# Batching the masked products and transposes of an RWKV-7 chunk over two and four chunks in a hybrid trunk kernel

### What does this kernel compute?

```python
def step(s, inp):
    r_t, w_t, k_t, v_t, kk_t, a_t = inp
    sa = jnp.einsum('bhvk,bhk->bhv', s, -kk_t)
    s = (s * w_t[:, :, None, :] + sa[..., None] * (kk_t * a_t)[:, :, None, :]
         + v_t[..., None] * k_t[:, :, None, :])
    return s, jnp.einsum('bhvk,bhk->bhv', s, r_t)
```

### What was edited?

The first step of a group went chunk by chunk: three banks for each chunk, each bank read by VectorE (multiply by a mask) and then by ScalarE (copy of the transposes), and a `yield` after each chunk. Now it goes by pairs of chunks, with four banks for a pair: two hold masked products alone and are read by one VectorE instruction each, one holds four transposes of 128 columns and is read by two ScalarE instructions, and one holds four more and is read by one. The third kind of masked product moves into a second loop, four chunks to a bank and to a VectorE instruction. The masks are broadcast over the chunks. The matmuls are the same ones. There are 4 + 2 `yield`s in place of 8.

```diff
-                for c in range(NCHB):
-                    ak = (uid, "AR", q, c)
+                def bc2(m, n):
+                    return m.unsqueeze(1).to_broadcast([C2, n, m.shape[1]])
+
+                for c0 in range(0, NCHB, 2):
+                    cs = (c0, c0 + 1)
+                    rk = [(uid, "BK", c) for c in cs] + [(uid, "AR", q, c) for c in cs]
                     bk, bkey = nextbank()
-                    P.add("pe", lambda e: e.matmul(bk[0:C2, 0:2 * C2], lhsT=BK_pad[:, c, 0:C2], rhs=ARq[:, c, :], start=True, stop=True),
-                          reads=[(uid, "BK", c), ak], writes=[bkey])
-                    P.add("pe", lambda e: e.matmul(bk[0:C2, 2 * C2:300], lhsT=Bh_pad[:, c, :], rhs=ident_bf, start=True, stop=True),
-                          reads=[(uid, "Bh", c), "identbf"], writes=[bkey])
-                    P.add("dve", lambda e: e.tensor_tensor(out=NRB[0:C2, c, 0:2 * C2], in0=bk[0:C2, 0:2 * C2], in1=mask1[:, 0:2 * C2], op=ALU.mult),
-                          reads=[bkey, "consts"], writes=[(uid, "NRBm", c)])
-                    P.add("act", lambda e: e.activation(out=NRB[0:C2, c, 2 * C2:300], in_=bk[0:C2, 2 * C2:300], func=AF.Copy),
-                          reads=[bkey], writes=[(uid, "NRBt", c)])
+                    for j, c in enumerate(cs):
+                        P.add("pe", lambda e: e.matmul(bk[0:C2, j * 2 * C2:(j + 1) * 2 * C2], lhsT=BK_pad[:, c, 0:C2], rhs=ARq[:, c, :], start=True, stop=True),
+                              reads=rk, writes=[bkey])
+                    P.add("dve", lambda e: e.tensor_tensor(out=NRB[0:C2, c0:c0 + 2, 0:2 * C2], in0=bk[0:C2, 0:4 * C2].rearrange("p (c x) -> p c x", x=2 * C2),
+                                                           in1=bc2(mask1, 2), op=ALU.mult),
+                          reads=[bkey, "consts"], writes=[(uid, "NRBm", c) for c in cs])
...
                     bk3, bkey3 = nextbank()
-                    P.add("pe", lambda e: e.matmul(bk3[0:C2, 0:C2], lhsT=BK_pad[:, c, C2:2 * C2], rhs=ARq[:, c, C2:2 * C2], start=True, stop=True),
-                          reads=[(uid, "BK", c), ak], writes=[bkey3])
-                    P.add("pe", lambda e: e.matmul(bk3[0:C2, C2:C2 + 128], lhsT=Kh_pad[:, c, :], rhs=ident_bf, start=True, stop=True),
-                          reads=[(uid, "Kh", c), "identbf"], writes=[bkey3])
-                    P.add("pe", lambda e: e.matmul(bk3[0:C2, C2 + 128:342], lhsT=V_pad[:, c, :], rhs=ident_bf, start=True, stop=True),
-                          reads=[(uid, "Vp", c), "identbf"], writes=[bkey3])
-                    P.add("dve", lambda e: e.tensor_tensor(out=RKV[0:C2, q, c, 0:C2], in0=bk3[0:C2, 0:C2], in1=mask2[:, 0:C2], op=ALU.mult),
-                          reads=[bkey3, "consts"], writes=[(uid, "RKVm", q, c)])
-                    P.add("act", lambda e: e.activation(out=RKV[0:C2, q, c, C2:342], in_=bk3[0:C2, C2:342], func=AF.Copy),
-                          reads=[bkey3], writes=[(uid, "RKVt", q, c)])
+                    for j, c in enumerate(cs):
+                        P.add("pe", lambda e: e.matmul(bk3[0:C2, j * 128:(j + 1) * 128], lhsT=Bh_pad[:, c, :], rhs=ident_bf, start=True, stop=True),
+                              reads=[(uid, "Bh", c), "identbf"], writes=[bkey3])
+                        P.add("pe", lambda e: e.matmul(bk3[0:C2, 256 + j * 128:256 + (j + 1) * 128], lhsT=ARq[:, c, 0:C2], rhs=ident_bf, start=True, stop=True),
+                              reads=[(uid, "AR", q, c), "identbf"], writes=[bkey3])
+                    P.add("act", lambda e: e.activation(out=NRB[0:C2, c0:c0 + 2, 2 * C2:300], in_=bk3[0:C2, 0:256].rearrange("p (c x) -> p c x", x=128), func=AF.Copy),
+                          reads=[bkey3], writes=[(uid, "NRBt", c) for c in cs])
+                    P.add("act", lambda e: e.activation(out=NTY[0:C2, c0:c0 + 2, 2 * C2:300], in_=bk3[0:C2, 256:512].rearrange("p (c x) -> p c x", x=128), func=AF.Copy),
+                          reads=[bkey3], writes=[(uid, "NTYt", c) for c in cs])
+                    bk4, bkey4 = nextbank()
...
+                    P.add("act", lambda e: e.activation(out=RKV[0:C2, q, c0:c0 + 2, C2:342], in_=bk4[0:C2, 0:512].rearrange("p (c x) -> p c x", x=256), func=AF.Copy),
+                          reads=[bkey4], writes=[(uid, "RKVt", q, c) for c in cs])
+                    yield
+                for c0 in range(0, NCHB, 4):
+                    bk5, bkey5 = nextbank()
+                    for j in range(4):
+                        c = c0 + j
+                        P.add("pe", lambda e: e.matmul(bk5[0:C2, j * C2:(j + 1) * C2], lhsT=BK_pad[:, c, C2:2 * C2], rhs=ARq[:, c, C2:2 * C2], start=True, stop=True),
+                              reads=[(uid, "BK", c), (uid, "AR", q, c)], writes=[bkey5])
+                    P.add("dve", lambda e: e.tensor_tensor(out=RKV[0:C2, q, c0:c0 + 4, 0:C2], in0=bk5[0:C2, 0:4 * C2].rearrange("p (c x) -> p c x", x=C2),
+                                                           in1=bc2(mask2, 4), op=ALU.mult),
+                          reads=[bkey5, "consts"], writes=[(uid, "RKVm", q, c0 + j) for j in range(4)])
                     yield
                 ev_A[g].done = True
```

More of the change, by code:

```diff
@@ L949, in chunk_thread @@
                 ARq = AR_pad[:, q]
-                for c in range(NCHB):
-                    ak = (uid, "AR", q, c)
-                    bk, bkey = nextbank()
-                    P.add("pe", lambda e: e.matmul(bk[0:C2, 0:2 * C2], lhsT=BK_pad[:, c, 0:C2], rhs=ARq[:, c, :], start=True, stop=True),
-                          reads=[(uid, "BK", c), ak], writes=[bkey])
-                    P.add("pe", lambda e: e.matmul(bk[0:C2, 2 * C2:300], lhsT=Bh_pad[:, c, :], rhs=ident_bf, start=True, stop=True),
-                          reads=[(uid, "Bh", c), "identbf"], writes=[bkey])
-                    P.add("dve", lambda e: e.tensor_tensor(out=NRB[0:C2, c, 0:2 * C2], in0=bk[0:C2, 0:2 * C2], in1=mask1[:, 0:2 * C2], op=ALU.mult),
-                          reads=[bkey, "consts"], writes=[(uid, "NRBm", c)])
-                    P.add("act", lambda e: e.activation(out=NRB[0:C2, c, 2 * C2:300], in_=bk[0:C2, 2 * C2:300], func=AF.Copy),
-                          reads=[bkey], writes=[(uid, "NRBt", c)])
-                    bk2, bkey2 = nextbank()
[L962 to L969, removed]
-                    bk3, bkey3 = nextbank()
-                    P.add("pe", lambda e: e.matmul(bk3[0:C2, 0:C2], lhsT=BK_pad[:, c, C2:2 * C2], rhs=ARq[:, c, C2:2 * C2], start=True, stop=True),
-                          reads=[(uid, "BK", c), ak], writes=[bkey3])
-                    P.add("pe", lambda e: e.matmul(bk3[0:C2, C2:C2 + 128], lhsT=Kh_pad[:, c, :], rhs=ident_bf, start=True, stop=True),
-                          reads=[(uid, "Kh", c), "identbf"], writes=[bkey3])
-                    P.add("pe", lambda e: e.matmul(bk3[0:C2, C2 + 128:342], lhsT=V_pad[:, c, :], rhs=ident_bf, start=True, stop=True),
-                          reads=[(uid, "Vp", c), "identbf"], writes=[bkey3])
-                    P.add("dve", lambda e: e.tensor_tensor(out=RKV[0:C2, q, c, 0:C2], in0=bk3[0:C2, 0:C2], in1=mask2[:, 0:C2], op=ALU.mult),
-                          reads=[bkey3, "consts"], writes=[(uid, "RKVm", q, c)])
-                    P.add("act", lambda e: e.activation(out=RKV[0:C2, q, c, C2:342], in_=bk3[0:C2, C2:342], func=AF.Copy),
-                          reads=[bkey3], writes=[(uid, "RKVt", q, c)])
@@ new lines, in bc2 @@
+                def bc2(m, n):
[3 more added lines that the diff above has]
+                    rk = [(uid, "BK", c) for c in cs] + [(uid, "AR", q, c) for c in cs]
+                    bk, bkey = nextbank()
+                    for j, c in enumerate(cs):
[4 more added lines that the diff above has]
+                          reads=[bkey, "consts"], writes=[(uid, "NRBm", c) for c in cs])
+                    bk2, bkey2 = nextbank()
+                    for j, c in enumerate(cs):
+                        P.add("pe", lambda e: e.matmul(bk2[0:C2, j * 2 * C2:(j + 1) * 2 * C2], lhsT=ARq[:, c, 0:C2], rhs=BK_pad[:, c, :], start=True, stop=True),
+                              reads=rk, writes=[bkey2])
+                    P.add("dve", lambda e: e.tensor_tensor(out=NTY[0:C2, c0:c0 + 2, 0:2 * C2], in0=bk2[0:C2, 0:4 * C2].rearrange("p (c x) -> p c x", x=2 * C2),
+                                                           in1=bc2(mask3, 2), op=ALU.mult),
+                          reads=[bkey2, "consts"], writes=[(uid, "NTYm", c) for c in cs])
+                    bk3, bkey3 = nextbank()
+                    for j, c in enumerate(cs):
+                        P.add("pe", lambda e: e.matmul(bk3[0:C2, j * 128:(j + 1) * 128], lhsT=Bh_pad[:, c, :], rhs=ident_bf, start=True, stop=True),
[7 more added lines that the diff above has]
+                    bk4, bkey4 = nextbank()
+                    for j, c in enumerate(cs):
```

(7 more changed lines are left out.)

### What does the profiler show before the change?

How to read it: one execution, slowest core, us unless ns; L and a number is a source line. 1 busy time by engine, 2 the same in 40 slices (tenths; PEclk the granted TensorE clock), 3 DMA queues, 4 the chain that set the end, 5 groups by cost and what they waited for, 6 DMA issues and landing times.

```text
span 6335.9 us, 100939 instructions; the slowest of 8 cores (6312.2 to 6335.9 us)
## 1 busy us (share of the span) xinstructions
PE 4142.5 (65%) x31248; PEld 2908.2 (46%) x31248; DVE 2684.0 (42%) x6042; ACT 2424.8 (38%) x6430; POOL 692.8 (11%) x948
## 2 busy tenths in 40 slices
PE   6995446465556566799689764464646464668985
PEld 4663234343434345466356433353535353555653
DVE  2122455555555556212221225464646465652121
ACT  2221454545445454222222224454545454542221
POOL 0013001010100000100310220010100010101012
PEclk9997666666666666799799876666666666658997
DMA  4442212111111120344244331111111111103433
GB/s 107 67 67 37 40 19 34 19 31 23 29 24 30 21 33 10 54 72 69 37 67 67 58 46 28 28 24 29 23 29 23 26 28 24 33 8 60 67 61 90
DMA packets 141203, 260.23 MB, mean 41 GB/s; under 512 B 12688, under 2 KB 45840, under 8 KB 138640
## 3 DMA queue, kind: packets, MB, share of 16 engines
q0 software_dynamic: 136800, 236.36, 23.8%
q1 hardware_dynamic: 3888, 17.42, 0.8%
HBM read 481.68 MB, written 8.39 MB: 77 GB/s over the span
## 4 chain that ended last, share of the span: by engine, by line
PE 51%; DVE 16%; ACT 16%; issue 10%; DMA 3%; POOL 2%; ACTq 1%; DVEq 0%; SPq 0%; POOLq 0%
PE bank L165 51%; DVE arena L165 16%; ACT arena L165 16%; POOL arena L165 2%; DMA arena<-ffn_win 1%; DMA arena<-mix_wout 1%; ACTq L162 1%; DMA arena<-ffn_wout 0%; DVEq L162 0%; SPq L165 0%; DMA arena<-mix_win 0%; DMA arena<-consts 0%; ACT L165 0%; POOLq L162 0%; POOLq L1188 0%
## 5 line engine op out<-in xcount | busy, mean ns | idle before, releaser
L165 PE MATMUL bank<-arena 128*128 128x344 bf16 (+8 forms) x31248 | 4142.5, 305 | 2151.0 <-ACT arena L165 1405.7
L165 PEld LDWEIGHTS bank<-arena 128*128 128x128 bf16 (+4 forms) x31248 | 2908.2, 131 | 3384.7 <-issue 2365.6
L165 ACT ACTIVATE arena<-bank 128x344 f32<-128x344 f32 (+9 forms) x4380 | 1496.5, 373 | 2982.9 <-PE bank L165 2840.7
L165 ACT ACTIVATE arena<-arena 128x344 f32<-128x344 f32 (+8 forms) x1889 | 877.5, 480 | 813.8 <-DVE arena L165 635.9
L165 DVE SCALAR_TENSOR_TENSOR arena<-arena 128x344 f32<-128x344 f32 (+2 forms) x1092 | 685.1, 653 | 905.6 <-ACT arena L165 778.4
L165 DVE TENSOR_TENSOR arena<-arena 128x344 f32<-128x344 f32 (+2 forms) x1140 | 581.7, 513 | 581.1 <-ACT arena L165 527.8
L165 DVE TENSOR_TENSOR arena<-arena,bank 128x344 bf16<-128x344 f32 x528 | 270.6, 513 | 1256.1 <-PE bank L165 954.2
L165 DVE CAST arena<-bank 86x344 bf16<-86x344 f32 (+3 forms) x1248 | 564.3, 458 | 234.1 <-PE bank L165 216.4
L165 DVE TENSOR_TENSOR arena<-bank,arena 86x172 bf16<-86x172 f32 (+2 forms) x1200 | 308.8, 305 | 182.8 <-PE bank L165 172.8
L165 POOL DMA_DIRECT2D arena<-mix_win x276 | 146.9, 534 | 2051.5 <-PE bank L165 2047.5
L165 POOL TENSOR_TENSOR arena<-arena 128x344 f32<-128x344 f32 x288 | 298.6, 1060 | 400.8 <-DVE arena L165 400.8
(11 more groups left out here) (6 smaller groups left out, 9.9 us busy)
## 6 DMA issues: line engine op xcount, KB each, us to landing
arena<-ffn_win POOLq DMA_DIRECT2D x176, 512.0 KB, 5.3
arena<-mix_win POOLq DMA_DIRECT2D x276, 256.0 KB, 4.4
arena<-ffn_wout POOLq DMA_DIRECT2D x64, 704.0 KB, 6.7
arena<-mix_wout POOLq DMA_DIRECT2D x96, 256.0 KB, 4.2
arena<-xT SPq DMA_DIRECT2D x8, 1024.0 KB, 13.3
outT<-arena SPq DMA_DIRECT2D x8, 1024.0 KB, 11.2
arena<-consts SPq DMA_DIRECT2D x1, 451.0 KB, 15.7
arena<-lora_w POOLq DMA_DIRECT2D x2, 128.0 KB, 4.1
```

The lines of the kernel that those rows point to most:

```text
L165: ins = getattr(eng, name)(*args, **kwargs)
```

### How long did it take before?

| | us |
|---|---|
| time, median of 2 runs | 6375.77 (6338.63 to 6412.91) |
| the profiled execution's own time | 6337.48 |
| its span, slowest core | 6335.9 |
| span of the other cores | 6312.2 to 6331.4 |
| TensorE busy (matmul) | 4142.5 (65%) |
| VectorE busy | 2684.0 (42%) |
| ScalarE busy | 2424.8 (38%) |
| GpSimd busy | 692.8 (11%) |

### Did it help?

The changed kernel takes 6288.77 us (median of 13 runs, 6216.95 to 6427.05), and the kernel before, timed beside it, 6397.78 us (10 runs, 6333.64 to 6484.98). So the changed kernel is faster by about 1.5%, and its time is inside the predicted range of 6150 to 6375 us. The profiled execution of the changed kernel took 6272.87 us. These are the last lines of the list of cores, of before and then of after: span and mean granted clock.

The account below looks back on a forecast made before the run. The prediction took evacuation, ScalarE first, to bound the masking step: 2.3 us saved (2.1 evacuations, 0.2 bank wait) x 48 = 110 us, against a few us for two moved state turns. It forecast 6265 us, range 6150 to 6375 us.

Parts of the forecast that it names:

- The step is bound by evacuation, ScalarE first.: Masking step opening each of 48 head-pair groups: evacuation sets its time, ScalarE busy 8.90 of 10.70 us, VectorE 6.00.
- ScalarE goes from 7.4 to 5.3 us and VectorE from 7.1 to 5.1 us.: Masking step, per group: evacuations fall from 48 to 22, so both engines lose about 2.1 us.
- ScalarE no longer waits for VectorE to leave the bank, 0.2 us a group, 10 us in all.: Masking step: each bank has readers on one engine only, which adds 0.2 us to each group's saving.
- Two state turns slide into the squaring, where TensorE pays for them, a few us in all.: State recurrence: its 8 turns find 6 in the masking step; two move into TensorE-bound squaring, costing a few us.
- If TensorE is left at 0.50 of its clock there, about 6,490 us.: Masking step, strongest opposite case: TensorE's 7.65 us become 13.2; chance of slower by over 2% was 0.08.

### Why was the prediction right in size and wrong in cause?

The predicted 6265 us and the measured 6288.77 us lie close, and the direction was right, but most of the gain came from another place than forecast. The main cause of the measured outcome is that the chunk thread gives up control 6 times in the masking step in place of 8, so two turns of the serial state recurrence, 0.9 to 1.0 us each when nothing covers them, move under the squaring work that follows. The two mixer stages took 3675 us before and 3558 us after, 117 us less. With all of the batching kept and the step cut into 8 turns again they took 3654 us, so 21 of the 117 us were left; with none of the batching and only the turns cut from 8 to 6 they took 3610 us, which gives 65. With two empty turns added to the changed kernel the time is that of before, ratio 1.001 (0.9995 to 1.0025), where the change without them has 0.9847 (0.9784 to 0.991); turns without work cost more than turns with it, so this run is the harshest of the three.

- **"The step is bound by evacuation, ScalarE first."** This is the step that failed. In the masking step before, cut by TensorE's weight loads, ScalarE was busy for 7.25 of 9.40 us and VectorE for 6.57. These rows overlap, too: at the distances from start to start given below, the 16, 8 and 8 copies of 128, 256 and 128 columns in the step take 16 x 0.158 + 8 x 0.264 + 8 x 0.158 = 5.9 us (an estimate) of its 9.59 us. The waits form a circle: in the sixth group's step before, VectorE waited 2.6 us for TensorE, ScalarE 1.7 us for TensorE, and TensorE 1.7 us for ScalarE. With 6 turns the claim comes nearer to the truth: there ScalarE's copies, split, run without a gap for 6.27 of the 8.86 us of that step, and merging them does save a little. The prediction's window ended with ScalarE's last copies, which made it look fuller (8.90 of 10.70 us).
- **"ScalarE goes from 7.4 to 5.3 us and VectorE from 7.1 to 5.1 us."** Counts and mean durations were right (the 512 column copy took 0.599 us, 0.58 estimated; the 344 column product 0.507, taken as 0.508). But durations of queued instructions overlap: a 128 column copy is 0.275 us long and frees ScalarE after 0.158 us. Merging two saves 0.05 us, not the 0.17 us of the sum (2 x 0.275 - 0.377). With ScalarE's copies split again the changed kernel's mixer stages took 31 us more, where durations had promised 90, and splitting VectorE's products as well changed 2 us, within the spread of the cores. The rows of before already said so: 320 copies of 0.275 us are 88 us, and their row was busy for 80.4 us. The Trainium skill, "Perfetto Trace Analysis", section "Optimizing Scalar/DVE Operations", gives an overhead of about 51 ns for an instruction of ScalarE on PSUM, as time of the engine, and says that the profiled latency has about twice this, since half of it overlaps with the next instruction. By that figure merging 12 copies saves 12 x 0.051 = 0.6 us a group, an estimate of 29 us in all. The trace agrees on the 51 ns: 0.264 us for 256 columns and 0.477 for 512 are 0.83 ns a column and 0.05 us fixed. It doesn't agree on the factor: at 0.83 ns a column the row of 0.275 us has 0.17 us fixed, over three times as much.
- **"ScalarE no longer waits for VectorE to leave the bank, 0.2 us a group, 10 us in all."** The wait is gone from the rows, but no run shows its worth alone. New banks, together with another dealing of the work over the 6 turns, gave 23 us, and 16 of them in the step of the first group of each layer (53.3 to 45.2 us); in the other groups the step was 9.12 us either way.
- **"Two state turns slide into the squaring, where TensorE pays for them, a few us in all."** The prediction saw the move and had its sign wrong. The squaring got shorter, 59.87 to 58.49 us, 63 us over 46 groups, though it held eight matmuls more. The granted clock isn't the reason: at the same clock in it (0.606 and 0.609) the squaring took 58.70 us with 6 turns and 60.01 us with 8. In its first rounds TensorE stands still for 2 to 3 us at a time (1.96 and 3.04 us in the sixth group after the change) behind the work of the front thread (it prepares the next group's operands) on VectorE and ScalarE, so its busy share over the whole squaring is about half (20.19 of 38.13 us); I had read it from the last 15 us of it, where it is full. With the old evacuations and banks and only the turns cut to 6, the mixer stages took 3610 us against 3675: 65 of the 117 us.
- **"If TensorE is left at 0.50 of its clock there, about 6,490 us."** It didn't happen: the step of the sixth group has a granted clock of 0.85 after the change, 0.94 before.

The 117 us that the mixer stages lost are, in the order in which the runs add the parts: 65 us for 6 turns, 23 us for the banks and the other dealing of the work, 29 us for the merged evacuations. The parts don't add independently: the banks and the merging without the cut in turns gave 21 us, so the turns on top of them are worth 96 us.

That the predicted time came so near is luck: two sizes that were wrong cancelled. The evacuations were credited 2.1 us a group and gave 0.6; the turns were charged a few us and gave 65 to 96.

### What carries over to other kernels?

When a change merges instructions in a program that several generated threads share, count what it does to the turns too: first change only the place of the yields, and see what that alone gives. Price a queued instruction by the distance from its start to the next start, not by its duration, and compare count times mean with the busy time of the row: where the product is larger, they overlap. A serial chain (here PSUM to SBUF to the next matmul, 0.9 us a turn) was best spread over work that was ready, but moved further it ran into another thread's long wait: with 4 turns the mixer stages were 48 us slower than with 6.

### What did the runs show of the hardware?

- Back-to-back ScalarE copies from PSUM of 128, 256 and 512 columns (86 partitions) start 0.158, 0.264 and 0.477 us apart, while their rows are 0.275 to 0.33, 0.38 to 0.46 and 0.60 us long. A queue of copies even lengthens the rows (the 128 column copy from 275 to 325 ns mean) while their starts stay as far apart. The Trainium skill, "ScalarE: Activation LUTs", section "Step-by-step: what each stage is for", gives 0.833 ns an element and lane; the trace agrees, 0.213 us for 256 columns more is 0.832 ns.
- VectorE's masked products from PSUM start 0.154, 0.243 and 0.422 us apart at the closest at 86, 172 and 344 columns (0.433 mostly at 344), and are 0.233, 0.323 and 0.503 us long. That is 1.04 ns a column and 0.065 us fixed, so 14 products fewer save VectorE up to 0.9 us a group, an estimate. It is more than ScalarE saves, and none of it is seen in the time: with the products split, too, the mixer stages took 3587 us, against 3589.
- The link from PSUM through a ScalarE copy of 128 columns to the next matmul of the state recurrence took 0.89 to 1.02 us a turn, whether or not 8 other matmuls stood in it; the copy's row is 0.28 us of it.
- Kernels with the same matmuls were granted different mean clocks in the squaring, 0.593 (two empty turns) to 0.640 (4 turns). The one with the lowest wasn't the slowest there: 59.45 us, against 60.01 us at 0.609.
